# Query weights 2 and 3 loaded with query weights 1, first expert rows placed in the ring, output weights kept as two halves

## The diff under test

Query weights 2 and 3 are loaded directly behind query weights 1, with no wait for rows. The four places of the first rows are gone: every row goes into the ring of 6, whose first place is now the one at 88 KB. The output weights are two tiles, one for each half of the columns, and for tiles 2 and 3 the projection runs first half for both tiles, then second half for both. Row 1 waits for the first halves (6 projections done), row 3 for all 8; the wait for the sums into x is gone from the gathers and stands ahead of one score copy on ScalarE, as `tmp` moves to the score's place. The normalization root of tile 2 comes ahead of row 3 and not of row 4. Each row from 6 on waits until the row 6 before it was added.

```diff
+def out_count(i, half):
+    return 2 * i + half + 1 if i < 2 else 3 + i + 2 * half
...
-        w_out = tile("w_out", 36, 8192).rearrange("p (k n) -> p k n", k=8)
+        w_out = [tile(f"w_out_{half}", 36 + 16 * half, 4096).rearrange("p (k n) -> p k n", k=8) for half in (0, 1)]
...
-        tmp = tile("tmp", 92, 1024)
+        tmp = tile("tmp", 72, 1024)
...
-        ring = [tile(f"ring_{n}", kb, 2048) for n, kb in enumerate((36, 44, 52, 60, 88, 96))]
-        first_rows = [tile(f"first_row_{n}", kb, 2048) for n, kb in enumerate((108, 116, 156, 164))]
+        ring = [tile(f"ring_{n}", kb, 2048) for n, kb in enumerate((88, 36, 44, 52, 60, 96))]
...
-            return first_rows[n] if n < 4 else ring[n % RING]
+            return ring[n % RING]
...
             q.wait_ge(s["p_o"], NU)
             for n in range(1, 4):
-                if n > 1:
-                    q.wait_ge(s["v_z"], 2 * n - 2)
-                    q.wait_ge(s["p_acc"], 2 * n - 2)
                 for half in (0, 1):
                     load_query(n, half)
...
-                if n == 0:
-                    q.wait_ge(s["p_o"], NU)
-                if n == 4:
+                if n == 1:
+                    q.wait_ge(s["p_out"], 6)
+                if n == 3:
                     root_x(2)
                     q.wait_ge(s["p_out"], 8)
-                    q.wait_ge(s["v_x1"], 16)
...
-                    elif n - RING >= 4:
+                    else:
                         q.wait_ge(s["p_acc"], added_by_pe(n - RING + 1))
...
-                    t = e.matmul(bank[out_bank(i, half)], mixed, w_out[:, k, H[half]], start=(k == 0), stop=(k == 7))
+                    t = e.matmul(bank[out_bank(i, half)], mixed, w_out[half][:, k, :], start=(k == 0), stop=(k == 7))
...
-                    project_out(2 + (t - 5) // 4, (t - 5) // 2 % 2, range(4 * (t % 2 == 0), 4 * (t % 2 == 0) + 4))
+                    project_out(2 + (t - 5) // 2 % 2, (t - 5) // 4, range(4 * (t % 2 == 0), 4 * (t % 2 == 0) + 4))
...
-                        e.dma_start(w_out[:, :, H[half]], a["w_out"].rearrange("(k p) n -> p k n", p=128)[:, :, H[half]]).then_inc(s[f"d_wout{half}"], 16)
+                        e.dma_start(w_out[half], a["w_out"].rearrange("(k p) n -> p k n", p=128)[:, :, H[half]]).then_inc(s[f"d_wout{half}"], 16)
...
+                        if m == 2:
+                            q.wait_ge(s["v_x1"], 16)
                         e.activation(score[:, 512 * m:512 * m + 512], bank[7], ACT.Copy).then_inc(s["a_sc"], 1)
...
-                q.wait_ge(s["p_out"], 2 * i + half + 1)
+                q.wait_ge(s["p_out"], out_count(i, half))
```

## The computation

```python
x = x + gate1[:, None, :] * (mixed @ w_out[layer])
h2 = modulate(rms_norm(x, norm2_g[layer]), shift2, scale2)
x = x + gate2[:, None, :] * peer(h2, w_query[layer], sub_keys[layer], u_experts[layer], v_experts[layer])

def peer(h, w_query, sub_keys, u_experts, v_experts):   # for each chunk xc of 128 tokens
    qh = (xc @ w_query).reshape(PEER_CHUNK, PEER_HEADS, PEER_QDIM)
    ...                                                 # scores with sub_keys, two top_k, idx and gate g
    u_sel = u_experts[idx]
    v_sel = v_experts[idx]
    z = jnp.einsum('td,thkd->thk', xc, u_sel)
    a = (jax.nn.gelu(z.astype(jnp.float32)) * g).astype(xc.dtype)
    return jnp.einsum('thk,thkd->td', a, v_sel)
```

## Baseline

| what | before |
|---|---|
| time, median of 3 runs | 2247.22 us |
| profiled execution: span (its own time is not listed beside the 3 runs) | 2244.4 us |
| PE / DVE / ACT / POOL busy share of the span | 90% / 60% / 38% / 41% |
| gathers (software queue) | 536.90 MB in 512 rows, 58.1% of 16 engines' span |
| loads and stores (hardware queue q1) | 111.51 MB, 13.8% |
| query weights | 8 loads of 1024 KB |

### Profiler output for the unedited kernel

The page is one execution under the profiler, slowest core; times in us unless marked ns, Lnnn a source line. Parts: engine busy times, 40 slices in busy tenths (PEclk is TensorE's granted clock), DMA queues, the critical chain, the costliest instruction groups (busy, mean ns, idle before and its releaser), DMA issues. The chain is left out here.

```text
span 2244.4 us, 21634 instructions
## 1 busy us (share of the span) xinstructions
PE 2010.7 (90%) x6736; PEld 1105.7 (49%) x6736; DVE 1356.7 (60%) x3074; ACT 858.5 (38%) x2260; POOL 930.4 (41%) x633
## 2 busy tenths in 40 slices
PE   7999898898898899988767889898889999999999
PEld 5787543333333333333323333333335566888887
DVE  6333456787778777787666667857445563433432
ACT  2453323454444444444333334434334343321321
POOL 0793025576656666665445656555630010000000
PEclk9999999999999999999899999999999999999999
DMA  9443339999999999999999999999972003233221
GB/s 378 178 149 124 121 125 413 421 419 417 417 411 416 416 417 412 416 418 407 418 416 405 419 421 408 418 412 414 417 301 110 1 1 94 94 101 105 95 94 57
DMA packets 120292, 655.12 MB, mean 292 GB/s; under 512 B 11097, under 2 KB 29553, under 8 KB 49393
## 3 DMA queue, kind: packets, MB, share of 16 engines
q0 software_dynamic: 73728, 536.90, 58.1%
q1 hardware_dynamic: 43504, 111.51, 13.8%
q10 hardware_dynamic: 2944, 5.33, 0.6%
HBM read 651.60 MB, written 2.10 MB: 291 GB/s over the span
## 5 line engine op out<-in xcount | busy, mean ns | idle before, releaser
L980 PE MATMUL bank<-ring,diag 128*128 128x512 f32 x1912 | 936.6, 617 | 184.5 <-ACT diag L1509 182.1
L641 POOL DMA_INDIRECT ring<-in_uv,idx x508 | 780.8, 1537 | 535.6 <-PE bank L980 232.0
L2143 DVE CUSTOM_DVE_ANT_0 zjunk<-ring,h 128x1024 bf16<-128x1024 f32 x508 | 622.3, 1225 | 368.2 <-DMA ring<-in_uv,idx 365.8
L980 PEld LDWEIGHTS bank<-ring,diag 128*128 128x128 f32 x1912 | 342.3, 191 | 718.4 <-ACT diag L1509 453.0
L1500 ACT ACTIVATE zg<-z 128x1 f32<-128x1 f32 x512 | 103.5, 202 | 726.6 <-DVE z L2143 726.3
L1509 ACT ACTIVATE diag<-ident,weight 128x128 f32<-128x128 f32 x482 | 193.4, 401 | 15.7
L2313 DVE TENSOR_TENSOR ml_lo<-mlp_raw,ml_hi 128x2048 fp32r<-128x2048 f32 x32 | 73.4, 2293 | 114.5 <-ACT ml_hi L1633 114.5
L896 PE MATMUL bank<-w_q,h2T 128*128 128x512 f32 x256 | 130.7, 602 | 3.5 <-ACT h2T L1406 1.8
L577 POOL TENSOR_SCALAR stats<-stats 128x1 f32<-128x1 f32 (+2 forms) x25 | 8.0, 319 | 292.5 <-ACT slot L1591 109.0
L1633 ACT ACTIVATE ml_hi<-mlp_raw 128x2048 fp32r<-128x2048 f32 x32 | 61.1, 1908 | 121.8 <-PE bank L679 107.6
L677 PE MATMUL bank<-hTm_hi,ml_hi 128*128 128x512 f32 (+2 forms) x272 | 103.6, 381 | 1.6 <-DVE hTm_lo L2308 1.6
(11 more groups left out here) (252 smaller groups left out, 2694.0 us busy)
## 6 DMA issues: line engine op xcount, KB each, us to landing
ada_w<-in_w_ada SPq DMA_DIRECT2D x24, 1024.0 KB
mlp_raw<-in_w_up SPq DMA_DIRECT2D x16, 1024.0 KB, 5.5
mlp_raw<-in_w_down SPq DMA_DIRECT2D x16, 1024.0 KB, 5.0
win_raw<-in_w_in SPq DMA_DIRECT2D x9, 1024.0 KB, 6.8
w_q<-in_w_query SPq DMA_DIRECT2D x8, 1024.0 KB, 10.1
ring<-in_uv,idx POOLq DMA_INDIRECT x508
w_kvb<-in_w_in SPq DMA_DIRECT2D x8, 640.0 KB, 36.3
x<-in_x SPq DMA_DIRECT2D x8, 512.0 KB, 13.0
```

The costliest lines, as they stand in the source:

```text
L641: e.indirect_dma_start(row(n), None, a["uv"], bass.IndirectOffsetOnAxis(ap=idx[i][:, j:j + 1], axis=0)).then_inc(s[f"d_ring{n % RING}"], 16)
L980: t = e.matmul(bank[2 * (i % 2) + half], diag[added_by_pe(n) % 4], row(n)[:, 1024 + 512 * half:1536 + 512 * half], start=(j == 0), stop=(j ...
L2143: e.tensor_tensor_reduce(out=zjunk, in0=row(n)[:, 0:1024], in1=h2[:, i, :], scale=1.0, scalar=0.0, op0=ALU.mult, op1=ALU.add, accum_out=z[ ...
```

## Timing with the edit

About level: a run takes 0.38% less time than it did.

The changed kernel took 2240.84 us (median of 7 runs, 2236.70 to 2244.51) beside 2250.32 us before (7 runs, 2245.67 to 2257.49). The ratio is 0.9962 with a 95% interval of 0.9946 to 0.9978, so 8.6 us of 2250.32 are gained, with 5.0 to 12.2 us inside the interval; the two medians lie 9.5 us apart. The profiled execution took 2240.38 us, with a span of 2238.6 us (2244.4 us before).

A forecast was written before the change was run, and what follows sets the result against it. The prediction took the DMA engines to bound the kernel from about 345 us to the last gather. Loads worth 10.0 us less 0.5 us at the start gave 9.5 us or 0.42%: 2237.7 us, range 2233.5 to 2242.

The forecast's parts named there:

- What bounds the stretch: From about 345 us to the last gather: DMA engines bound the kernel at 419 GB/s; what is moved before is free.
- The loads' worth: Query parts 2 and 3, four loads of 4.19 MB, leave the full stretch: 10.0 us at 419 GB/s, all on the path.
- Row 3: At the start: row 3 waits for the last projection (330.3 us); the hole at 330 to 335 us moves forward, hardly grows.
- the 2 us: At the start: rows 4 and 5 leave some 2 us earlier than before, behind row 3.
- the step that failed: At the start: row 6 leaves 2.7 us later, rows 3 to 5 hide about half; later rows waited for row 6 before already.
- the term: Net loss at the start, put at 0.5 us by estimate.
- TensorE's query work: At the start: TensorE, busy with query part 1 until 337 us, ends row 0 near 338.9 us, so row 6 waits.
- Both terms: The forecast's gain of 10.0 us from the loads and its loss of 0.5 us at the start.
- The rival: Rows 6 to 15 hang on TensorE during query part 2: five 2.7 us holes, 13.5 us, giving 2251 us; no chance of its own.

## Afterwards

### Why the prediction came out nearly right, and which terms were mis-sized

**The main cause.** Four loads of query weights, 4.19 MB, left a stretch that the DMA engines bound and went to one in which they idled. With this alone reversed (ring kept, loads beside the gathers) gather 100 of the 512 was issued 8.95 us later after the first gather; with the loads alone left out of the kernel before (other experts are then chosen, with gathers the same in number and size) it was issued 8.84 us sooner. Some 2.0 us of this are given back at the start, and the kernel as a whole went from 2250.32 to 2240.84 us, ratio 0.9962 (0.9946 to 0.9978).

**What bounds the stretch.** The forecast took the DMA engines as the bound from about 345 us to the last gather, with what is loaded ahead of it free. That held: the changed kernel shows share 1.01 and 424 GB/s at 355 to 360 us, and 1.01 and 428 GB/s at 295 to 300 us, where the kernel before had 0.01. The Trainium skill, "DMA: Bandwidth & Descriptors", section "Issuing engines are not separate DMA queues", states that DMAs from the scalar, sync and gpsimd engines run on the same 16 DMA engines and interleave. This case's traces agree: loads issued by SyncE beside gathers issued by GpSimd moved 419 to 433 GB/s together in the kernel before (344 to 365 us), hardly more than the gathers alone in the changed kernel (423 to 424 at 349 to 365 us), and so the loads pushed the gathers back.

**The loads' worth.** It was put at 10.0 us (4.19 MB at 419 GB/s) and measured 8.8 to 8.95, so it was 12% too high. The forecast took all of the loads to be paid, but the stretch was not full from its start. With the ring kept and the loads back beside the gathers, the DMA engines moved 0.42 MB more in the first 30 us from the first gather on (303 instead of 289 GB/s), in holes that are otherwise idle; that is 1.0 us by estimate and accounts for the difference there. With the old places less of it is visible: from 25 to 35 us after the first gather the DMA engines moved 429 GB/s with the loads, and without them 424 and 410 in the two stretches of 5 us, which is some 0.3 us in 10. The other 0.8 us there were not traced to a cause.

**Row 3.** The forecast said that the hole ahead of row 3's data would move forward and hardly cost anything, as rows 4 and 5 leave some 2 us sooner. The outcome held, the 2 us did not. Row 3 left 7.6 us later after the first gather, and rows 4 and 5 only 0.4 and 0.7 us sooner (13.06 and 14.32 us instead of 13.50 and 15.04); the DMA share at 330 to 335 us fell from 0.58 to 0.41. But in the kernel that kept this and gave rows 6 to 9 places of their own, most of the start's cost was gone, and at gather 100 all of it.

**Rows 6 to 9, the step that failed.** The forecast let row 6 leave 2.7 us later, as it now waits until row 0 is added, had the transfers of rows 3 to 5 hide half of that, took later rows to have waited for the row 6 before them already, and charged 0.5 us for the start. For rows 7 to 9 that was wrong: in the kernel before, rows 6 to 9 came behind first rows in places of their own and waited for no sum on TensorE (the `n - RING >= 4` that the diff takes out). Measured after the first gather, row 6 left 3.5 us later (20.64 instead of 17.14), rows 7 to 9 left 3.2 to 3.6 us later, and the DMA share fell to 0.77 for 5 us. The cost was 1.95 to 2.06 us at gather 100, four times the term, and giving rows 6 to 9 own places took back 1.99 of it there. The forecast also named TensorE's query work as what makes row 0 late. With that work taken away TensorE waited 4.58 us for row 0's diagonal, and row 6 left no sooner, 20.93 us after the first gather: row 0's sum could start only 1.26 us earlier, as the weights' own chain through VectorE and ScalarE, with a table load of 1.28 us in it, ends almost as late, and the first two rows then took 5.15 us instead of 3.69 at a mean granted clock of 0.66.

**The sum and the rival.** 10.0 less 0.5 was forecast, 9.5 us; the traces up to gather 100 give 8.9 less 2.0, 6.9 us, and the runs 8.6 us with 5.0 to 12.2 inside the interval. Both terms erred to the hopeful side. That 2240.84 us lies within the forecast's 2233.5 to 2242 is in part luck: the forecast counted from 2247.22 us, the median of three runs before, where seven have 2250.32, and single runs of that kernel lie up to 12 us apart. The rival, in which rows 6 to 15 each leave a hole while TensorE works through query part 2, came about only in its first rows: rows 6 to 9 cost most of the 2 us above and not 13.5, gather 10 left 29.00 us after the first in both kernels, and from 350 us on the DMA share was 1.01.

### What to carry to other kernels

In a stretch where the DMA engines stand at full share, a load moved ahead of it into idle time was worth nearly its bytes over the rate, here 8.4 to 9.1 us for 10.0; what fits into holes of the stretch was not paid. If the room for it is taken from spare buffers of the first transfers, look at the first reuse of each place: its release moves from an early use of the data to the last one, and of that difference, here 3.5 us for row 6, some 2 us were lost. To measure effects under half a per cent beside runs that scatter as much, compare one event late in the stretch with one at its start in each trace; here such marks added up within 0.1 us across four kernels at gather 100 and within 0.7 us at four others up to gather 400, but not at the last gather. So look at several marks.

### What the runs showed of the hardware

- The time behind the gathers differs between executions with the granted clock of TensorE. From the last row's sum to the end it was 584 us in the two traces of before and after, and 597 us in the kernel with the loads put back (1663.84 to 2260.5), with no change of the code there. Over the traces of all six kernels it was 584 to 586 us in three and 597 in three. The windows of the kernel with the loads put back show the lower clock:

```profile
1800.00:1900.00 100.00, 97.80 (x446) 60.24 (x446) 49.91 (x115) 36.02 (x79) 9.74 (x14) 0.94 0.14 43
1900.00:2000.00 100.00, 98.43 (x451) 84.02 (x450) 42.80 (x43) 37.65 (x45) 0.75 (x2) 0.95 0.26 84
```

  where the changed kernel has

```profile
1800.00:1900.00 100.00, 96.93 (x484) 63.52 (x483) 49.28 (x100) 35.59 (x73) 6.97 (x12) 1.00 0.16 52
1900.00:2000.00 100.00, 100.00 (x443) 82.81 (x442) 42.36 (x39) 35.57 (x39) 0.00 (x0) 1.00 0.30 96
```

  This is why whole times of single executions, 12 to 19 us apart in one kernel, could not settle a question of 2 us.
- Work taken from TensorE did not make the next work earlier in full. After 4.58 us without matmuls the mean granted clock was 0.66 over 335 to 340 us, between the levels of 1.2 and 2.4 GHz (0.5 and 1.0), and 8 matmuls took 5.15 us where they take 3.69 at full clock.
